# Hybrid attention and retention encoder on eight cores: own tiles' state products later in the tile, weight pieces and the retention mix reordered, one early projection moved

**Profile.** The page is one execution under the profiler, slowest core; times in us unless marked ns, Lnnn a source line. Parts: engine busy times, 40 slices in busy tenths (PEclk is TensorE's granted clock), DMA queues, the critical chain, the costliest instruction groups (busy, mean ns, idle before and its releaser), DMA issues.

```text
span 910.9 us, 12310 instructions; the slowest of 8 cores (888.8 to 910.9 us)
## 1 busy us (share of the span) xinstructions
PE 854.0 (94%) x4268; PEld 705.4 (77%) x4268; DVE 519.2 (57%) x981; ACT 318.6 (35%) x636; POOL 260.5 (29%) x179
## 2 busy tenths in 40 slices
PE   0799999999999999999999999999987899989998
PEld 0687888878888788878888888888776678878886
DVE  5887567445666376534474465453455667565742
ACT  0513433323433255343444444333343233322310
POOL 1222312224443233633344336322121131311000
PEclk9978888889999999999999999999988999999999
DMA  8953753249965576899769778731652256437432
GB/s 253 335 185 87 241 177 111 60 141 250 307 179 159 167 206 198 236 270 295 220 199 275 239 215 266 209 107 49 199 210 85 73 173 210 143 109 263 137 122 80
DMA packets 104532, 169.46 MB, mean 186 GB/s; under 512 B 30423, under 2 KB 65239, under 8 KB 100887
## 3 DMA queue, kind: packets, MB, share of 16 engines
q1 hardware_dynamic: 103184, 168.60, 60.5%
q10 hardware_dynamic: 1287, 0.08, 0.1%
HBM read 140.28 MB, written 32.29 MB: 189 GB/s over the span
## 4 chain that ended last, share of the span: by engine, by line
PE 76%; issue 7%; DMA 5%; DVE 5%; SPq 3%; POOL 2%; ACT 1%; DVEq 0%; POOLq 0%; ACTq 0%
PE bank L1629 55%; PE bank L1790 6%; PE bank L1635 4%; DMA xT<-in_xT 3%; PE bank L1747 3%; PE bank L1735 2%; PE bank L1723 2%; DMA rg_in<-rg_d 2%; DVE bias L1202 1%; SPq L484 1%; PE bank L1667 1%; DVE normed L1322 1%; POOL x_lo L792 1%; DMA table<-table_d 1%; DVE y L1259 0%
## 5 line engine op out<-in xcount | busy, mean ns | idle before, releaser
L1629 PE MATMUL bank<-w_hi,x_hi 128*128 128x512 f32 x864 | 362.8, 420 | 5.3 <-DVE w_lo L1186 5.3
L1629 PE MATMUL bank<-w_lo,x_hi 128*128 128x512 f32 x864 | 347.5, 402 | 0.0
L1629 PE MATMUL bank<-w_hi,x_lo 128*128 128x512 f32 x864 | 347.3, 402 | 0.0
L792 POOL TENSOR_TENSOR x_lo<-xT,x_hi 128x1024 fp32r<-128x1024 f32 x54 | 131.6, 2438 | 298.5 <-ACT x_hi L885 297.7
L1629 PEld LDWEIGHTS bank<-w_hi,x_hi 128*128 128x128 f32 x864 | 169.8, 197 | 42.3 <-issue 5.5
L1629 PEld LDWEIGHTS bank<-w_hi,x_lo 128*128 128x128 f32 x864 | 169.2, 196 | 36.8
L1629 PEld LDWEIGHTS bank<-w_lo,x_hi 128*128 128x128 f32 x864 | 169.6, 196 | 33.0 <-issue 2.4
L1259 DVE SCALAR_TENSOR_TENSOR y<-bank,x_rstd,bias 128x512 f32<-128x512 f32 x96 | 71.5, 747 | 73.4 <-PE bank L1629 68.7
L885 ACT ACTIVATE x_hi<-xT 128x1024 fp32r<-128x1024 f32 x54 | 57.3, 1061 | 98.7 <-PE bank L1629 66.2
L814 POOL TENSOR_TENSOR biased<-table,row_mask 128x480 f32<-128x480 f32 x48 | 50.1, 1055 | 66.0 <-ACT probs L992 42.5
L992 ACT ACTIVATE probs<-biased,neg_max 128x480 f32<-128x480 f32 x48 | 33.4, 697 | 96.7 <-DVE neg_max L1393 96.5
(11 more groups left out here) (141 smaller groups left out, 937.9 us busy)
## 6 DMA issues: line engine op xcount, KB each, us to landing
xT<-in_xT SPq DMA_DIRECT2D x54, 512.0 KB, 5.0
x_tok<-in_x SPq DMA_DIRECT2D x32, 512.0 KB, 7.1
w_raw<-in_w_in SPq DMA_DIRECT2D x16, 1024.0 KB, 8.3
table<-table_d SPq DMA_DIRECT2D x24, 480.0 KB, 7.9
kT<-kT_d SPq DMA_DIRECT2D x12, 768.0 KB, 7.4
ada<-in_ada SPq DMA_DIRECT2D x6, 1024.0 KB, 20.8
q_step<-q_d SPq DMA_DIRECT2D x48, 128.0 KB, 5.9
v_step<-v_d SPq DMA_DIRECT2D x24, 240.0 KB, 6.0
```

The lines of the kernel that those rows point to most:

```text
L792: nc.gpsimd.tensor_tensor(x_lo[:, v % 2], xT[:, v % 2], x_hi[:, v % 2].bitcast(F32), ALU.subtract).then_inc(lo_made, 1)
L1629: last = T.matmul(to, x[:, par, k], wt[b % 4][:, k], start=(k == 0 and j == 0), stop=(k == KB - 1 and j == 2))
```

**Starting point.**

| what | value |
|---|---|
| time, median of 3 runs | 906.28 us |
| profiled execution: its own time, its span | 913.02 us, 910.9 us |
| spans of cores 0 to 7 | 893.8, 888.8, 910.9, 907.4, 889.3, 893.3, 891.7, 896.6 us |
| PE / DVE / ACT / POOL busy | 854.0 (94%) / 519.2 (57%) / 318.6 (35%) / 260.5 (29%) us |
| 600 to 640 us: PE busy, granted clock | 40.00 of 40.00, 1.00 |
| 675 to 740 us: PE busy, DVE busy, granted clock | 50.56 and 40.47 of 65.00, 0.87 |
| 740 to 775 us: PE busy, granted clock | 35.00 of 35.00, 1.00 |
| 775 to 840 us: PE busy, DVE busy, granted clock | 60.04 and 40.39 of 65.00, 0.97 |
| 840 to 911 us: PE busy, granted clock | 66.67 of 71.00, 1.00 |
| 100 to 150 us: PE busy, granted clock | 50.00 of 50.00, 0.81 (core 2; cores 0, 4 and 7 have 0.98 to 0.99 from 50 to 200) |

**Computes.**

```python
def encoder_layer(x, c, norm_gain, w_ada, b_ada, w_in, ...):
    shift, scale, gate = jnp.split(jax.nn.silu(c) @ w_ada + b_ada, 3, axis=-1)
    h = rms_norm(x, norm_gain) * (1 + scale[:, None]) + shift[:, None]
    proj = h @ w_in            # D_MODEL 1024 -> 8 blocks of 512 columns
    qa, ka, va, ga, qr, kr, vr, gr = jnp.split(proj, ..., axis=-1)
    # group A: 2-D neighbourhood attention, 8 heads of 64
    na = neighborhood_attention(rms_norm(qa), rms_norm(ka), va, na_rpb) * jax.nn.silu(ga)
    # group B: retention both ways, 4 heads of 128, chunks of 128 tokens
    qr, kr = rotary(qr), rotary(kr) * RET_HEAD_DIM ** -0.5
    fwd = retention_chunkwise(qr, kr, vr, lg_f, strict=False)
    bwd = flip(retention_chunkwise(flip(qr), flip(kr), flip(vr), lg_b, strict=True))
    ret = rms_norm(fwd + bwd, ret_out_gain) * jax.nn.silu(gr)
    return x + gate[:, None] * (jnp.concatenate([na, ret], axis=-1) @ w_out)

def retention_chunkwise(q, k, v, log_gamma, strict):
    s = einsum('bhnid,bhnjd->bhnij', q, k) * dmat       # within a chunk
    o_intra = einsum('bhnij,bhnjd->bhnid', s, v)
    kv = einsum('bhnjd,bhnje->nbhde', k_dec, v)         # the chunk's state
    # scan: S = chunk_decay * S + kv_n ; o_cross = q_dec @ S_prev
    return o_intra + o_cross
```

**Change tried.** The own tiles' `key_values` moves from phase 1 to phase 5 of the following visit (in visit A2 + 1 from phase 5 to 7), and `next_forward` from phase 4 to phase 6. The weight pieces of the own tiles' visits come earlier by one visit or less, are spread 2, 3, 3, 4, 4, and VectorE makes two of them in phase 1 and the rest in phase 4 rather than all after phase 6. In the D visits `weigh` and `cross_part` come ahead of the gate's affine step, and squares, means and mix of the output (`o_square`, `o_mean`, `o_mix`, `o_power`) come a visit later. In the first part the first half of visit 3 is projected, into another PSUM bank, before the second bias sum, and transposes of the heads stand in the middle of a projection's second half.

```diff
--- before.py
+++ after.py
@@ -86,7 +86,7 @@
     SPLIT_AT[5 + min(_p // 3, 4)].append(16 + _p)
     SPLIT_AT[B0 + 3 + _p * 7 // 16].append(32 + _p)
     SPLIT_AT[C0 + 2 + _p // 4].append(48 + _p)
-    SPLIT_AT[ATTENDED + 1 + _p // 4].append(64 + _p)
+    SPLIT_AT[ATTENDED + (0, 0, 1, 1, 1, 2, 2, 2, 3, 3, 3, 3, 4, 4, 4, 4)[_p]].append(64 + _p)
 assert SLOT * (STEPS + 2) + PHASE0 <= PHASES * (ATTENDED - A2) and ATTENDED + 5 == D0
 
 LOAD_AT = {v: [] for v in range(VISITS)}
@@ -94,7 +94,7 @@
     LOAD_AT[4 + (_h + 1) // 2].append((2 + _h // 2, _h % 2))
     LOAD_AT[B0 + 1 + _h].append((4 + _h // 2, _h % 2))
     LOAD_AT[C0 + max(_h, 1)].append((6 + _h // 2, _h % 2))
-    LOAD_AT[ATTENDED + _h // 2].append((8 + _h // 2, _h % 2))
+    LOAD_AT[ATTENDED - 1 + _h // 2 * 2].append((8 + _h // 2, _h % 2))
 
 SPREAD_AT = 3
 GATE_AT = A2 + 3
@@ -358,9 +358,15 @@
 
         def proj_bank(v, n):
 
+            if v == 3:
+                return bank[2 if n else 6]
             if group(v) == "A":
                 return bank[(2 * v + n + 2) % 6 if v < B0 else (2 * v + n) % 3]
             return bank[2 * (v % 2) + n]
+
+        def segment_bank(r):
+
+            return bank[6 if r >= SEGMENTS[1] else 7]
 
         def bias_buffer(m):
 
@@ -670,9 +676,6 @@
                     store_heads(w - 2)
                 if 1 < w + 1 < VISITS and group(w + 1) in "AD":
                     load_trig(w + 1)
-                if w == ATTENDED:
-                    load_block(8, 0)
-                    load_block(8, 1)
                 for t in slots_in(w):
                     if t == 0:
                         load_table(0)
@@ -704,8 +707,7 @@
                     store_bias_table((w - TABLES_AT) // STRIP_ROWS, (w - TABLES_AT) % STRIP_ROWS)
                 if w < VISITS:
                     for b, half in LOAD_AT[w]:
-                        if b != 8:
-                            load_block(b, half)
+                        load_block(b, half)
                 if w == D0:
                     sp.wait_ge(aff0, D0)
                     sp.dma_start(ret_gain[:], a["ret_gain"].partition_broadcast(P)).then_inc(ret_gain_in, 16)
@@ -862,8 +864,9 @@
                                    allow_small_or_imprecise_dtypes=True).then_inc(pos_made, 1)
                 if D0 < w:
                     gain(w - 1)
-                if D0 + 2 < w:
-                    o_power(w - D0 - 3)
+                if D0 + 3 < w:
+                    o_power(w - D0 - 4)
+            o_power(OWN - 3)
             o_power(OWN - 2)
             o_power(OWN - 1)
 
@@ -1046,8 +1049,8 @@
             square_x(1)
             act.wait_ge(expo_made, 1)
             nc.scalar.activation(expo[:], expo[:], ACT.Exp).then_inc(decays_made, 1)
+            high(3)
             take_bias(0)
-            high(3)
             square_x(2)
             high(4)
             take_bias(1)
@@ -1062,6 +1065,8 @@
                     square_heads(v)
                 if 4 < w + 1 < VISITS:
                     high(w + 1)
+                if D0 + 3 < w:
+                    o_square(w - D0 - 4)
                 if attending:
                     attend(phase - 1)
                     attend(phase)
@@ -1082,7 +1087,7 @@
                         attend(phase + e)
                         if e == 2 and w == A2 + 1:
                             decay_keys(A2)
-                        if e == (6 if own(w) == 0 else 4):
+                        if e == (6 if own(w) >= 0 else 4):
                             if own(w - 1) > 0:
                                 take_kvb(own(w - 1))
                             decay_keys(w)
@@ -1101,8 +1106,6 @@
                     take_turned(w - 1 - D0)
                     if w == VISITS - 1:
                         o_high(0)
-                if D0 + 2 < w < VISITS:
-                    o_square(w - D0 - 3)
                 if D0 < w < VISITS:
                     begin_part(w - 1 - D0)
             take_turned(OWN - 1)
@@ -1288,7 +1291,7 @@
                 at_least(dve, seg_taken, s)
                 for n, to in enumerate((f_state[:, 0], b_state0[:])):
                     if s == 0:
-                        last = V.tensor_scalar(to, bank[6][:], seg_mask[:, n, s:s + 1], None, ALU.mult)
+                        last = V.tensor_scalar(to, segment_bank(0)[:], seg_mask[:, n, s:s + 1], None, ALU.mult)
                     else:
                         last = V.scalar_tensor_tensor(out=to, in0=bank[6][:], scalar=seg_mask[:, n, s:s + 1], in1=to,
                                                       op0=ALU.mult, op1=ALU.add)
@@ -1471,6 +1474,11 @@
                 dve.wait_ge(x_landed[f % 2], 16 * (f // 2 + 1))
                 V.tensor_tensor(y_out[:, f % 2], y_out[:, f % 2], x_in[:, f % 2], ALU.add).then_inc(added, 1)
 
+
+            def prepare(pieces):
+                for p in pieces:
+                    shift(p)
+                    split_lo(p)
 
             affine(0, 0)
             affine(1, 0)
@@ -1500,6 +1508,10 @@
                     norm_heads(v, [p for p in SPLIT_AT[w] if is_shifted(p)])
                 if g == "D" or w <= B0:
                     rotate(v)
+                n = w - 2 - D0
+                if 0 <= n < OWN - 2:
+                    weigh(n)
+                    cross_part(n)
                 affine(v, 1)
                 if w + 1 in STAT_OF and not attending:
                     mean_x(STAT_OF[w + 1])
@@ -1508,13 +1520,17 @@
                         attend(phase + e)
                         if e == 1 and w + 1 in STAT_OF:
                             mean_x(STAT_OF[w + 1])
+                        if e == 1 and w >= ATTENDED:
+                            prepare(SPLIT_AT[w][:2])
                         if e == 3:
                             affine(w, 0)
                             rotate(w)
+                        if e == 4 and w >= ATTENDED:
+                            prepare(SPLIT_AT[w][2:])
                         for s in range(len(SEGMENTS) - 1):
                             if e == 4 and rope_index(w) == SEGMENTS[s + 1]:
                                 take_segment(s)
-                        if e == 4 and own(w - 1) >= 0:
+                        if e == 6 and own(w - 1) >= 0:
                             next_forward(own(w - 1))
                         if e == 5 and 0 < w - GATE_AT <= KB:
                             add_ada(2, w - GATE_AT - 1)
@@ -1522,9 +1538,10 @@
                             make_gate()
                 if w < VISITS:
                     for p in SPLIT_AT[w]:
-                        if g == "A":
+                        if g == "A" and not attending:
                             shift(p)
-                        split_lo(p)
+                        if not attending:
+                            split_lo(p)
                 if g in ("B", "C"):
                     heads_low(v)
                 if w == A2:
@@ -1532,19 +1549,17 @@
                     rotate(A2)
                 if w == D0:
                     make_within()
-                n = w - 2 - D0
                 if 0 <= n < OWN - 2:
-                    weigh(n)
-                    cross_part(n)
                     next_backward(n)
+                if D0 + 3 < w:
+                    o_mean(w - D0 - 4)
+                if D0 + 3 < w < VISITS:
+                    o_mix(w - D0 - 4)
+                if 0 <= n < OWN - 2:
                     finish_part(n)
                 if D0 < w <= D0 + 4:
                     for p in range(2 * (w - D0 - 1), 2 * (w - D0)):
                         w_out_low(p)
-                if 0 < n < OWN - 2:
-                    o_mean(n - 1)
-                    if n < 3:
-                        o_mix(n - 1)
                 if w == VISITS - 1:
                     o_low(0)
             cross_part(OWN - 2)
@@ -1607,6 +1622,8 @@
 
                 pe.wait_ge(w_shifted, KB * (b + 1))
                 at_least(pe, bias_made, b)
+                if b == 2:
+                    pe.wait_ge(seg_taken, 1)
                 if b == 6:
                     pe.wait_ge(na_scaled, STEPS)
                 T.matmul(bank[7][:], ones[:], bias_buffer(b), start=True, stop=True).then_inc(bias_summed, 1)
@@ -1644,7 +1661,11 @@
                     if r in SEGMENTS:
 
                         at_least(pe, seg_taken, SEGMENTS.index(r))
-                    states(bank[6], k_dec[:, v % 2], v, kv_done, r in SEGMENTS, r + 1 in SEGMENTS)
+                    if r == 0:
+                        pe.wait_ge(bias_made, 2)
+                    if r == SEGMENTS[1]:
+                        pe.wait_ge(aff0, 4)
+                    states(segment_bank(r), k_dec[:, v % 2], v, kv_done, r in SEGMENTS, r + 1 in SEGMENTS)
                     return
                 o = own(v)
                 if o == 0:
@@ -1801,16 +1822,19 @@
             project(2, 0)
             sum_bias(0)
             project(2, 1)
+            project(3, 0)
             sum_bias(1)
             for w in range(3, A2 + 1):
-                project(w, 0)
+                if w > 3:
```

(10 more changed lines are left out.)

**Predicted.** TensorE was taken to bound the kernel, busy 854.0 of 910.9 us, so only its idle time and lost clock could be won. Terms: 20 + 3 - 1 + 2 = 24 us, giving 882 us, range 872 to 893.

**Outcome.** The edit saved 3.6% of the run time.

The changed kernel takes 870.57 us (median of 4 runs, 869.99 to 885.71). Against the kernel before on the same chip the ratio is 0.9644, with a 95% interval of 0.9548 to 0.9739: faster by 2.6 to 4.5%.

What follows compares the result with a forecast made beforehand.

Steps and rivals of the forecast that it cites:

- The stops would vanish whole: Own tiles' visits: state products half a visit (about 5.4 us) later hide stops of 4.3 to 4.8 us, gaining 14.4 us.
- for what remains of a stop: Own tiles' visits: allowance for any stop left over, by which the 23.7 us gain was counted as only 20.
- The clock lost behind each stop: Own tiles' visits: slow state products and projections after a stop would regain full speed, three times 3.1 us.
- VectorE would keep up: Own tiles' visits: VectorE's about 12.5 us of work per visit is no more than TensorE's 12.7, so no growing lag.
- The feared way: Stop returns at phase 5 at half size, late mixes delay output projection 10 us: 904 us; no separate chance given.
- The D visits: Later mix frees the weighting TensorE awaits 3.6 us: 3 us gained, perhaps 1 lost again near the output projection.
- The first part: Before the own tiles' visits: visit 3's early projection and moved transposes remove single waits of 1 to 2 us: 2 us.

**Why the prediction was right in direction and nearly in size, and where it missed.**

**The main cause.** The kernel is faster because TensorE no longer stops in the own tiles' visits. Before, it stood still four times, 14.4 us in all, ahead of the products that make a tile's retention states, since the values they need were taken out of PSUM by VectorE only behind eight weight-piece operations. On core 2 these ran from 670.70 to 678.5 us, while the tile's projection had ended at 672.3 (timeline of DVE, first and last of them, which the rows ahead of the prediction leave out):

```profile
670.70 0.48 DVE L1200 TENSOR_SCALAR bias<-w_raw,mod 128x512 f32<-128x512 f32 x1
...
677.76 0.75 DVE L1186 SCALAR_TENSOR_TENSOR w_lo<-w_raw,mod,w_hi 128x512 fp32r<-128x512 f32 x1
```

With both measures of this stage undone (the state products back in phase 1, the weight pieces all behind phase 6) and the rest of the change kept, these four stops came back at 4.28, 4.73, 4.27 and 1.15 us, the stage took 109.7 us instead of 87.4, and the kernel took 890.83 and 897.01 us, level with the one before within the interval (ratio 0.9964, 0.9918 to 1.001), with the gain of the D visits still in it. These stops and what ran slow behind them are 22 of the 28 to 29 us gained.

**The stops would vanish whole: right.** The forecast was that moving the state products half a visit (5.4 us) later hides a stop of at most 4.8 us. With the state products late and the pieces in their old place the stage took 87.5 to 87.6 us. What was missed is that the other half of the measure does the same alone: with the state products back in phase 1 and the pieces spread over phases 1 and 4 it took 87.4 us. The two are alternatives. Holding back 3.7 us of the 23.7 "for what remains of a stop" was caution without a row behind it; nothing remained.

**The clock lost behind each stop: right in kind, a little large.** It was put at three times 3.1 us, 9.3 in all. With both measures undone, what ran slow behind the stops cost 3.0 + 3.0 + 1.6 + 0.2 = 7.8 us: behind the third stop only the state products ran slow (3.39 us for 1.78), and the 36 projections after them took 8.20 us, their full-speed time. The kernel before shows the same on core 2, 3.46 and 8.20 us, so the third 3.1 could have been read as 1.7. The cost put too high and the 3.7 us held back partly cancel: 20 us forecast, 21.7 measured.

**VectorE would keep up: right.** It was worked out that its 12.5 us of work in a visit fit into TensorE's 12.7. With the pieces back in their old place and the state products late this was put to the test: VectorE was busy 12.20 and 12.06 us in two visits of 12.68, and TensorE did not stop. In the changed kernel the pieces are spread over five visits rather than four, VectorE is busy 46.10 of the 60 us from 640 to 700, and it waits 1.60 us for TensorE at the end of a tile. The feared way, the stop coming back at half its size, did not occur.

**The D visits: mis-sized.** The forecast gave them 3 us, less 1 lost in the output projection. They brought 8.5 us (86.1 to 77.6), less 1.5 behind them. The step that failed is reading the gain off one line of waits, TensorE waiting 3.6 us for the weighted scores. The same stretch held more idle time than that line names: on core 2, 65.00 - 60.04 = 5.0 us between 775 and 840 us, at a granted clock of 0.97; on core 0, 6.6 us in the 86 us of the D visits. The idle time and the clock of the stretch were the terms to sum: on core 2, 5.0 and some 1.8 us (an estimate, 0.03 of 60.04), where the D visits then became 7.3 us shorter (84.9 to 77.6). The mechanism was right: before, ScalarE stood 5.7 to 6.5 us at a time waiting for the gate's read from DRAM before it could square a part, VectorE waited for that square, and the next tile's work, the weighting with it, stood behind both. Waits of ACT, 730 to 821 us, and the timeline of DVE, core 0, before:

```profile
ACT squared L1024 <- DMA rg_in<-rg_d: 18.2, 3, 6.5
```

```profile
772.56 0.69 DVE L1439 TENSOR_REDUCE o_stat<-squared 128x4 f32<-128x512 f32 x1 [6.04 <-ACT squared L1024]
```

With the delay of squares, means, powers and mix and the new order of the weighting undone, the D visits took 85.2 us again and the kernel 875.44; with only the order of the weighting on VectorE undone they stayed at 77.6 us. So the delay makes the gain.

**The first part: 2 us forecast, nothing measured.** Single waits of 1 to 2 us were to go. The wait for the normed heads (2.6 us on core 0) did go, that for the bias sum only shrank from 3.1 to 2.7 us, and TensorE waited 5.2 us in all (two waits, the longer 3.6) for the queries' read from DRAM instead of 0.5. On that core the named waits between 60 and 600 us were 8.6 us before and 10.1 after. Core 0 reached the sum of the gate at 625.0 us against 624.9. With this part undone the kernel took 866.53 and 867.53 us, no slower than with it. A wait that ends is only a gain if nothing behind it is waited for instead. Why the queries' read became the later one stays open; in the runs that keep this part the wait for it goes from 0.3 to 5.4 us, by core and run.

**The sum.** 20 + 2 + 2 = 24 us were forecast; the medians of the cores show 21.7 + 7.0 - 0.7, about 28, the difference of the spans being 28.7. The forecast of 882 us, a ratio of 0.973 to 906.28, lies in the measured interval of the ratio, but 870.57 us itself is 1.4 us below the stated low end of 872. Besides the D visits this comes from the starting point: 906.28 us is the median of three executions, the quickest of which took 898.76, and beside the experiments the kernel before took 895 to 901 us (once 907.19). On the profiled core 2 the low clock was to be seen, at 0.81 from 100 to 150 us where cores 0, 4 and 7 had 1.00.

**What to carry to other kernels.**

When an engine stops for a result of another that has been ready to be made for microseconds, look at what stands ahead of it in that engine's program: moving the consumer later or the filler work elsewhere are two cures for one wait, and one of them is enough. Size a stage by its idle time and its granted clock in that stretch, not by the one line of waits that has a name, and add what runs slow behind each stop (here 7.8 us for stops of 14.4). An instruction that waits for a round trip through DRAM belongs as late in an engine's program as its consumer allows, since everything behind it waits too. Such a wait only counts where it reaches the engine that bounds the stage: in the changed kernel ScalarE still waits up to 10.2 us for the store of a part, and TensorE does not stop.

**What the runs showed of the hardware.**

- After a stop of 4.3 to 4.7 us TensorE ran its next matmuls at half speed. With both measures of the own tiles' visits undone, 16 state products took 3.75 us on core 3 where they take 1.78 without a stop, at a granted clock of 0.50 from 664.28 to 668.00 us: the lower of its two levels, 1.2 and 2.4 GHz. The projections behind them were back at full speed after five or so (0.63 us each, then 0.39). It made the stops cost about 1.5 times their length, 22.2 us for 14.4. After the stop of 1.15 us the granted clock stayed at 1.00, and 8 products took 1.13 us where 0.89 was the rule.
- The weight-piece operations of VectorE with two inputs in SBUF take 0.75 us, but before the change one of them in each of the four visits took 2.67 to 2.88 (core 2). It overlaps GpSimd's making of `x_lo` each time. Timeline, core 2, before, DVE and then POOL:

```profile
674.33 2.67 DVE L1186 SCALAR_TENSOR_TENSOR w_lo<-w_raw,mod,w_hi 128x512 fp32r<-128x512 f32 x1
```

```profile
673.52 2.93 POOL L792 TENSOR_TENSOR x_lo<-xT,x_hi 128x1024 fp32r<-128x1024 f32 x1 [10.29 <-ACT x_hi L885]
```

  The piece ends 0.55 us after GpSimd's operation. The Trainium skill, page "SBUF — State Buffer", section "SBUF: two separate sides", says that VectorE, in an operation with two SBUF inputs, and a GpSimd operation that reads SBUF share a port pair that the one that starts first holds for a whole instruction while the other is blocked. The trace agrees: GpSimd started first, at 673.52, and the piece took 2.67 us for 0.75. So 1.9 of the 4.28 us of that stop would be this delay (an estimate from these rows; no run took it away alone). After the change the same delay is still there (2.38 us at 669.98 us on core 0) and costs nothing, as VectorE has time to spare.
